# Ordering the three products of each projection chunk by kind: hybrid attention and retention block with a mixture of experts, Trainium2

## The chip, the cores and the metric

The kernel runs on one core of one Trainium2 chip. The metric is device time in microseconds (us) from the first to the last instruction of an execution, with what lies around it, as the median of several executions. The engines are PE (TensorE, matrix products), PEld (its weight loads, which overlap the products), DVE (VectorE), ACT (ScalarE), POOL (GpSimd) and SP (SyncE, which issues most transfers).

## What is computed

One trunk layer for 256 latent tokens and 256 context tokens of width 2048, all in float32. The part that matters here is the combined input projection, whose seven groups of columns feed two families of heads, and the output projection:

```python
u_lat = modulate(rms_norm(h_lat, norm_mix_w[layer]), mod_lat[0], mod_lat[1])
u_ctx = modulate(rms_norm(h_ctx, norm_mix_w[layer]), mod_ctx[0], mod_ctx[1])
k_na, v_na, k_ret, v_ret, q_na, q_ret, g_ret = jnp.split(u_lat @ w_in[layer], LAT_SPLITS, axis=-1)
ck_na, cv_na, ck_ret, cv_ret = [to_heads(a) for a in jnp.split(u_ctx @ w_in[layer][:, :KV_COLS], CTX_KV_SPLITS, axis=-1)]
...
mix_lat = jnp.concatenate([from_heads(na), retention_output(ret, g_ret, ret_gn_w[layer])], axis=-1) @ w_out[layer]
h_lat = h_lat + mod_lat[2] * mix_lat
u2_lat = modulate(rms_norm(h_lat, norm_ffn_w[layer]), mod_lat[3], mod_lat[4])
h_lat = h_lat + mod_lat[5] * expert_choice_ffn(u2_lat, w_router[layer], w_gate[layer], w_up[layer], w_down[layer])
```

`expert_choice_ffn` routes 32 tokens to each of 16 experts, whose weights are 403 MB in all.

## The kernel before

**Stages.** First the modulation vectors and the projection of the first two blocks, interleaved; then the other projection blocks, with attention, retention and the rest of the modulation woven between them; then the output projection; then routing; then the 16 experts one after the other, their weights streamed from memory.

**Projection blocks.** Columns are projected in 14 blocks of 512 (`BLOCKS`, L30), numbered b = 0 to 13: kn, qn, vn, kn, qn, vn for the attention heads, then kr, qr, vr, gr, kr, qr, vr, gr for retention (n is neighbourhood, r is retention; k, q, v, g are keys, queries, values, gate). Blocks 14 to 17 are the output projection (`NB` is 14, `NO` is 4). Each block sums over 16 chunks k of 128 rows of its weights. A block has 4 tiles t where it serves 512 tokens (k and v) or 4 heads (qn), otherwise 2 (`tiles_of`, L66). A tile's sum stays in one PSUM bank (`bank_of`, L82: banks 0 to 3 for most blocks; block 1 puts two tiles each in banks 4 and 5; blocks 14 and 16 use 2 and 3).

**Split operands.** To get float32 accuracy from the fp32r format, weights and activations are each split into an upper part (rounded) and a lower part (the rest). Three products are summed: upper by upper, upper activations by lower weights, lower activations by upper weights. `split` on ACT (L971) copies the upper weights of a chunk into `whl[.., 0, :]` and counts `hi_split`; `split` on DVE (L1288) subtracts to give the lower weights in `whl[.., 1, :]` and counts `lo_split`. `whl` holds three chunks: ACT may not write chunk n + 3 until PE has counted chunk n in `chunk_used`. The activations of chunk k are split once, beside the first block that reads them: upper by ACT (`uh` at L1060 with `uh_ok`, in the output projection `mh` at L1071 with `mh_ok`), lower by DVE (`ul` at L1431 with `ul_ok`, `ml` at L1435 with `ml_ok`).

**Order on PE.** `project(b, k)` (L540) waits for the chunk's lower weights, and in blocks 0 and 14 for the lower activations of chunk k (these come last of their kind), then goes through the tiles; for each tile it issues the three products in a row, all into the tile's bank. Its matmuls are L559, L560, L561 in the blocks kn and qn (weights stationary) and L563, L564, L565 in the others (activations stationary). The last three chunks of block 17 are done tile by tile (`tiles` is given).

**Banks at a block's start.** At k = 0 a tile waits until the tile that had its bank before has been copied out (`wait_evacuated`, L360; `before`, L367). Even tiles are copied by ACT (L981, L983, L1002), odd tiles by DVE (L1299, L1301, L1317). DVE works strictly in the order written; at the end of a block its copies stand behind the split of a later chunk and often behind a step of the modulation sums (`mod_multiply`, L1271). In the last chunk of a block each tile counts `tile_done` when its sum is complete, so that its copy can start while PE works on the next tile.

**After the projections.** Weight transfers of the experts are issued by SP (L454); past the first six buffers each waits for PE to finish with a buffer (`moe_used`).

Of the kernel before, what the change touches and what calls it, by code (L numbers as in the profile page):

```python
# [15 lines left out]
KC = D // P  # L16
# [14 lines left out]
NB = len(BLOCKS)  # L31
# [29 lines left out]
def is_direct(b):  # L61

    return b < NB and BLOCKS[b][0] in ("kn", "qn")


def tiles_of(b):  # L66


    return 4 if b < NB and (BLOCKS[b][0][0] in "kv" or is_direct(b)) else 2


def place(b, k):

    return 2 * k + b if b < PAIRED else CHUNKS * b + k
# [7 lines left out]
def bank_of(b, t):  # L82

    if b == 1:
        return 4 + t % 2
    return t + (2 if b >= NB and (b - NB) % 2 == 0 else 0)


def query_cols(b, t):

    return slice(SEQ * (t // 2), SEQ * (t // 2) + SEQ) if b == 1 else slice(0, SEQ)
# [76 lines left out]
def build(nc, x, x_cols, cond, w_mod_a, w_mod_b, b_row, w_in, rpb, w_out,  # L168
# [3 lines left out]
    def at(name, kib, shape, dt=F32):  # L172
        return nc.alloc_sbuf_tensor_at(name, [P, *shape], dt, offset=16512 + int(kib * 1024))
# [26 lines left out]
    part = at("part", 156, [2, 512])  # L200
# [79 lines left out]
    def sem(name):  # L280
        return es.enter_context(nc.semaphore(name))
# [22 lines left out]
    u_aff, uh_ok, ul_ok = sem("u_aff"), sem("uh_ok"), sem("ul_ok")  # L304
    hi_split, lo_split, chunk_used, tile_done = sem("hi_split"), sem("lo_split"), sem("chunk_used"), sem("tile_done")
# [9 lines left out]
    mh_ok, ml_ok = sem("mh_ok"), sem("ml_ok")  # L315
# [20 lines left out]
    for n, item in enumerate(items):  # L336
        kind, b, q = item
# [22 lines left out]
    def wait_evacuated(eng, b, t):  # L360
        if b >= NB:
            eng.wait_ge(h_ready, 2 * (b - NB) + t + 1)
        else:
            eng.wait_ge(ev_dve if t % 2 else ev_act, n_even[b] + t // 2 + 1)

    last_user = {}
    before = {}  # L367
# [137 lines left out]
    def _(pe):  # L505
        mm = nc.tensor.matmul
# [33 lines left out]
        def project(b, k, tiles=None):  # L540

            cidx = place(b, k)
            if b == 0:
                pe.wait_ge(ul_ok, k + 1)
            if b == NB:
                pe.wait_ge(ml_ok, k + 1)
            pe.wait_ge(lo_split, cidx + 1)
            wh, wl = whl[:, cidx % (AHEAD + 1), 0, :], whl[:, cidx % (AHEAD + 1), 1, :]
            hi, lo = (uh, ul) if b < NB else (mh, ml)
            for t in range(tiles_of(b)) if tiles is None else tiles:  # L550
                if k == 0 and before[b, t]:
                    wait_evacuated(pe, *before[b, t])
                ps = bank[bank_of(b, t)][:, :]
                cols = slice(P * t, P * t + P)
                if is_direct(b):
                    n = SEQ if BLOCKS[b][0] == "qn" else 2 * SEQ
                    to = ps[:, query_cols(b, t)] if BLOCKS[b][0] == "qn" else ps
                    shared = b == 1
                    mm(to, wh[:, cols], hi[:, k, 0:n], start=k == 0 and not (shared and t >= 2), stop=False)  # L559
                    mm(to, wl[:, cols], hi[:, k, 0:n], start=False, stop=False)  # L560
                    last = mm(to, wh[:, cols], lo[:, k, 0:n], start=False, stop=k == KC - 1 and not (shared and t < 2))  # L561
                else:
                    mm(ps, hi[:, k, cols], wh, start=k == 0, stop=False)  # L563
                    mm(ps, hi[:, k, cols], wl, start=False, stop=False)  # L564
                    last = mm(ps, lo[:, k, cols], wh, start=False, stop=k == KC - 1)  # L565
                if t == tiles_of(b) - 1:
                    last.then_inc(chunk_used, 1)
                elif k == KC - 1:
                    last.then_inc(tile_done, 1)

        def turn_tile(b, t):

# [91 lines left out]
        def pair(k):  # L664

            for b in range(PAIRED):
                project(b, k)
# [22 lines left out]
        for i in range(1, MOD_BEFORE):  # L690
            mod_item(i, 0)
            mod_item(i, 1)
            if i >= 2:
                pair(2 * i - 2)
            mod_item(i, 2)
            mod_item(i, 3)
            project(0, 2 * i - 1)
            mod_sums(i)
            project(1, 2 * i - 1)
# [84 lines left out]
        for t in range(2):  # L784
            last = mm(bank[5][:, E * t:E * t + E], lpart[:, P * t:P * t + P], stack[:, 0:E], start=True, stop=True)
        last.then_inc(r_pe, 1)
        pe.wait_ge(r_dve, 2)
        for t in range(2):
            last = nc.tensor.transpose(bank[0][0:E, P * t:P * t + P], aff[:, t, :], ident)
# [7 lines left out]
        for i in range(2):  # L797
            for t in range(2):
                last = nc.tensor.transpose(bank[1][:, E * (2 * i + t):E * (2 * i + t) + E],
                                           affT[0:16, 1 + i, P * t:P * t + P], ident[0:16, 0:16])  # L800
# [4 lines left out]
        for t in range(2):  # L805
            srcs = [(ones_b, eq_b[:, 0, :])] * (t == 1) + [(tri_b, eq_b[:, t, :]), (ones_b, gt_b[:, 0, :]), (ones_b, gt_b[:, 1, :])]
            for i, (l, r) in enumerate(srcs):
                last = mm(bank[4][:, E * t:E * t + E], l[:, :], r, start=i == 0, stop=i == len(srcs) - 1)
        last.then_inc(r_pe, 1)
        pe.wait_ge(r_dve, 5)  # L810
        for t in range(2):
            srcs = [(ones_b, sel_b[:, 0, :])] * (t == 1) + [(tri_b, sel_b[:, t, :])]
            for i, (l, r) in enumerate(srcs):
                last = mm(bank[5][:, E * t:E * t + E], l[:, :], r, start=i == 0, stop=i == len(srcs) - 1)
# [967 lines left out]
```

## Time and profile before

| | us |
|---|---|
| median of 3 runs | 1712.52 |
| lowest and highest | 1711.59, 1713.84 |
| the profiled execution | 1712.32 |
| its span, first to last instruction | 1710.5 |

Busy shares of the span: PE 84%, PEld 50%, DVE 41%, ACT 20%, POOL 6%. The projections fill the time up to 752 us, with PE busy nearly throughout; the experts fill it from about 775 us, with the transfers busy throughout. A matmul's start is exact while its end is modelled, so the distance between the starts of two matmuls is the thing to read for speed, and idle time in front of one (in brackets) for a wait.

### The profile page before, as it was taken

The page shows a single profiled execution, that of the slowest core. Times are in us where ns is not written, and L with a number is a line of the kernel's source. Part 1 is how long each engine was busy: PE and PEld are TensorE (multiplying, and loading weights), DVE is VectorE, ACT ScalarE, POOL GpSimd, SP SyncE. Part 2 cuts the span into 40 slices and gives each one's busy share as a digit, 9 for nine tenths or more (in the row PEclk, how much of TensorE's full clock was granted, in tenths as well). Part 3 has the DMA queues.
Part 4 walks back from the last instruction along what each step waited for, and adds up shares of the span by engine and source line. Part 5 has one row for each costly group of instructions (what it writes and reads, how often), then busy time and mean ns, then how long its engine had stood idle before and what let it go on. Part 6 is the DMA issues. An engine that isn't in the chain of part 4 may idle for free.

```text
span 1710.5 us, 19406 instructions
## 1 busy us (share of the span) xinstructions
PE 1438.3 (84%) x7868; PEld 851.9 (50%) x7868; DVE 707.6 (41%) x1157; ACT 338.1 (20%) x584; POOL 101.0 (6%) x82
## 2 busy tenths in 40 slices
PE   8999999999999999979677677866877776777776
PEld 6668788777887777754223232321432222332212
DVE  4446777777767776662122032201212220321123
ACT  3333343233333245550000000000000000000001
POOL 0000000014312240000000000000000000000001
PEclk8999999999999999988888798788788887988787
DMA  9996658656646755589999999999999999999995
GB/s 397 420 419 215 223 199 313 231 193 255 234 172 225 287 203 178 178 357 374 428 428 428 427 428 427 428 428 427 427 428 428 428 428 427 427 429 427 426 427 242
DMA packets 54963, 593.02 MB, mean 347 GB/s; under 512 B 6232, under 2 KB 6360, under 8 KB 7136
## 3 DMA queue, kind: packets, MB, share of 16 engines
q1 hardware_dynamic: 53568, 585.13, 84.0%
q10 hardware_dynamic: 1312, 6.68, 1.0%
q8 instruction: 64, 1.05, 0.2%
q14 instruction: 19, 0.16, 0.0%
HBM read 589.69 MB, written 2.10 MB: 346 GB/s over the span
## 4 chain that ended last, share of the span: by engine, by line
PE 50%; DMA 43%; DVE 3%; issue 1%; ACT 1%; POOL 0%; DVEq 0%; POOLq 0%; SPq 0%; ACTq 0%
DMA ring_b<-in_w_down 19%; DMA ring_b<-in_w_up 17%; PE bank L563 8%; PE bank L565 7%; PE bank L564 7%; DMA ring<-in_w_up 5%; PE bank L892 4%; PE bank L848 3%; PE bank L559 3%; PE bank L560 2%; PE bank L561 2%; PE bank L515 2%; PE bank L829 2%; DMA ring<-in_w_down_last 1%; PE bank L820 1%
## 5 line engine op out<-in xcount | busy, mean ns | idle before, releaser
L1288 DVE TENSOR_TENSOR whl<-ring,whl 128x512 fp32r<-128x512 f32 x276 | 206.9, 752 | 139.6 <-ACT whl L971 138.6
L892 PE MATMUL bank<-ring,xg 128*32 128x512 f32 x1280 | 184.3, 711 | 86.5 <-DMA ring<-in_w_up 57.7
L971 ACT ACTIVATE whl<-ring 128x512 fp32r<-128x512 f32 x276 | 173.2, 629 | 274.3 <-PE bank L565 219.2
L563 PE MATMUL bank<-whl,uh 128*128 128x512 f32 x512 | 206.8, 404 | 6.1 <-DVE tmp L1317 1.9
L565 PE MATMUL bank<-whl,ul 128*128 128x512 f32 x512 | 199.9, 390 | 0.0
L564 PE MATMUL bank<-whl,uh 128*128 128x512 f32 x512 | 199.6, 390 | 0.0
L1617 DVE COPY gup<-bank 128x512 f32<-128x512 f32 x32 | 22.1, 692 | 412.1 <-PE bank L892 412.1
L892 PEld LDWEIGHTS bank<-ring,xg 128*32 128x32 f32 x1280 | 39.8, 121 | 216.2 <-DMA ring<-in_w_up 94.4
L1271 DVE SCALAR_TENSOR_TENSOR part<-ring,csT,part 128x1024 f32<-128x1024 f32 x104 | 141.7, 1363 | 0.1
L1181 ACT ACTIVATE gup<-bank 128x512 f32<-128x512 f32 x32 | 18.7, 597 | 619.3 <-PE bank L892 619.3
L829 PE MATMUL bank<-yy,gcur 128*128 128x512 f32 x256 | 121.2, 628 | 13.1 <-DVE yy L1569 13.1
L848 PE MATMUL bank<-ring,hT 128*32 128x512 f32 x720 | 110.0, 771 | 16.9 <-DVE hT L1622 14.5
L1569 DVE TENSOR_TENSOR yy<-bank,m 128x512 f32<-128x512 f32 x64 | 39.8, 684 | 192.1 <-PE bank L848 186.1
L563 PEld LDWEIGHTS bank<-whl,uh 128*128 128x128 f32 x512 | 96.4, 188 | 29.8 <-issue 4.4
L892 PE MATMUL bank<-ring_c,xg 128*32 128x512 f32 x496 | 72.2, 708 | 45.4 <-DMA ring_c<-in_w_up 36.0
L565 PEld LDWEIGHTS bank<-whl,ul 128*128 128x128 f32 x512 | 96.1, 188 | 20.6
L564 PEld LDWEIGHTS bank<-whl,uh 128*128 128x128 f32 x512 | 96.5, 188 | 19.1 <-issue 0.5
L1577 DVE TENSOR_TENSOR h<-h,bank 128x512 f32<-128x512 f32 x128 | 86.2, 686 | 23.2 <-PE bank L829 23.2
L829 PEld LDWEIGHTS bank<-yy,gcur 128*128 128x128 f32 x256 | 49.7, 200 | 91.7 <-issue 52.9
L559 PE MATMUL bank<-uh,whl 128*128 128x512 f32 (+1 forms) x256 | 91.0, 355 | 1.8 <-DVE ul L1431 1.3
L560 PE MATMUL bank<-uh,whl 128*128 128x512 f32 (+1 forms) x256 | 86.4, 337 | 0.0
L561 PE MATMUL bank<-ul,whl 128*128 128x512 f32 (+1 forms) x256 | 86.2, 337 | 0.0
(236 smaller groups left out, 1557.4 us busy)
## 6 DMA issues: line engine op xcount, KB each, us to landing
ring<-in_w_gate SPq DMA_DIRECT2D x49, 2048.0 KB, 23.5
ring<-in_w_down SPq DMA_DIRECT2D x45, 2048.0 KB, 25.9
ring<-in_w_mod_b SPq DMA_DIRECT2D x63, 1024.0 KB, 5.7
ring<-in_w_up SPq DMA_DIRECT2D x31, 2048.0 KB, 24.8
ring<-in_w_in SPq DMA_DIRECT2D x53, 1024.0 KB, 5.0
ring_b<-in_w_up SPq DMA_DIRECT2D x16, 2048.0 KB, 26.7
ring_c<-in_w_up SPq DMA_DIRECT2D x16, 2048.0 KB, 20.0
ring_b<-in_w_down SPq DMA_DIRECT2D x15, 2048.0 KB, 27.3
```

The source lines that it names most:

```text
L559: mm(to, wh[:, cols], hi[:, k, 0:n], start=k == 0 and not (shared and t >= 2), stop=False)
L560: mm(to, wl[:, cols], hi[:, k, 0:n], start=False, stop=False)
L561: last = mm(to, wh[:, cols], lo[:, k, 0:n], start=False, stop=k == KC - 1 and not (shared and t < 2))
L563: mm(ps, hi[:, k, cols], wh, start=k == 0, stop=False)
L564: mm(ps, hi[:, k, cols], wl, start=False, stop=False)
L565: last = mm(ps, lo[:, k, cols], wh, start=False, stop=k == KC - 1)
L829: mm((bank[cb] if t else bank[6 + cb % 2])[:, :], gcur[:, P * t:P * t + P], yy[:, cb, :], start=True, stop=True).then_inc(comb, 1)
L848: last = mm(bank[cb][32 * quad:32 * quad + 32, :], hT[:, r, :], w[:, r % 2, 512 * cb:512 * cb + 512], start=r < 4, stop=r >= 4)
L892: last = mm(bank[2 * m + half][32 * kk:32 * kk + 32, :], xg[:, 4 * j + kk, CAP * ei:CAP * ei + CAP], w[:, kk, 512 * half:512 * half + 512] ...
L971: a(whl[:, cidx % (AHEAD + 1), 0, :], slot_buf(slot[n])[:, 512 * (k % 4):512 * (k % 4) + 512], ACT.Copy).then_inc(hi_split, 1)
L1271: ins = v.scalar_tensor_tensor(out=acc, in0=w, scalar=csT[:, k, 0:1], in1=acc, op0=ALU.mult, op1=ALU.add)
L1288: v.tensor_tensor(whl[:, cidx % (AHEAD + 1), 1, :], slot_buf(slot[n])[:, 512 * (k % 4):512 * (k % 4) + 512], whl[:, cidx % (AHEAD + 1), 0, ...
```

## The change

In every chunk but the last of a block, and but the last three of block 17, PE now issues the upper by upper product of all tiles first, then the product with the lower activations of all tiles, then that with the lower weights of all tiles. Before each kind it waits only for that kind's operands: `hi_split` (with `uh_ok` or `mh_ok` in blocks 0 and 14), then `ul_ok` or `ml_ok` in these two blocks, then `lo_split`. At k = 0 the wait for a tile's bank stands before its upper by upper product. Chunk 15 (and what goes tile by tile) keeps three products per tile, with the lower weights last, behind all waits. `chunk_used` is still counted by the last matmul of the chunk.

```diff
--- before.py
+++ after.py
@@ -540,33 +540,59 @@
         def project(b, k, tiles=None):
 
             cidx = place(b, k)
-            if b == 0:
-                pe.wait_ge(ul_ok, k + 1)
-            if b == NB:
-                pe.wait_ge(ml_ok, k + 1)
-            pe.wait_ge(lo_split, cidx + 1)
             wh, wl = whl[:, cidx % (AHEAD + 1), 0, :], whl[:, cidx % (AHEAD + 1), 1, :]
             hi, lo = (uh, ul) if b < NB else (mh, ml)
-            for t in range(tiles_of(b)) if tiles is None else tiles:
-                if k == 0 and before[b, t]:
-                    wait_evacuated(pe, *before[b, t])
+
+            def product(t, part):
+
                 ps = bank[bank_of(b, t)][:, :]
                 cols = slice(P * t, P * t + P)
+                w = wl if part == 2 else wh
+                act_ = lo if part == 1 else hi
                 if is_direct(b):
                     n = SEQ if BLOCKS[b][0] == "qn" else 2 * SEQ
                     to = ps[:, query_cols(b, t)] if BLOCKS[b][0] == "qn" else ps
-                    shared = b == 1
-                    mm(to, wh[:, cols], hi[:, k, 0:n], start=k == 0 and not (shared and t >= 2), stop=False)
-                    mm(to, wl[:, cols], hi[:, k, 0:n], start=False, stop=False)
-                    last = mm(to, wh[:, cols], lo[:, k, 0:n], start=False, stop=k == KC - 1 and not (shared and t < 2))
+                    return mm(to, w[:, cols], act_[:, k, 0:n], start=part == k == 0 and not (b == 1 and t >= 2),
+                              stop=part == 2 and k == KC - 1 and not (b == 1 and t < 2))
+                return mm(ps, act_[:, k, cols], w, start=part == k == 0, stop=part == 2 and k == KC - 1)
+
+            def wait_part(part):
+
+                if part == 0:
+                    pe.wait_ge(hi_split, cidx + 1)
+                    if b == 0:
+                        pe.wait_ge(uh_ok, k + 1)
+                    if b == NB:
+                        pe.wait_ge(mh_ok, k + 1)
+                elif part == 1:
+                    if b == 0:
+                        pe.wait_ge(ul_ok, k + 1)
+                    if b == NB:
+                        pe.wait_ge(ml_ok, k + 1)
                 else:
-                    mm(ps, hi[:, k, cols], wh, start=k == 0, stop=False)
-                    mm(ps, hi[:, k, cols], wl, start=False, stop=False)
-                    last = mm(ps, lo[:, k, cols], wh, start=False, stop=k == KC - 1)
-                if t == tiles_of(b) - 1:
-                    last.then_inc(chunk_used, 1)
-                elif k == KC - 1:
-                    last.then_inc(tile_done, 1)
+                    pe.wait_ge(lo_split, cidx + 1)
+
+            mine = list(range(tiles_of(b)) if tiles is None else tiles)
+            if k == KC - 1 or tiles is not None:
+                for part in range(3):
+                    wait_part(part)
+                for t in mine:
+                    if k == 0 and before[b, t]:
+                        wait_evacuated(pe, *before[b, t])
+                    for part in range(3):
+                        last = product(t, part)
+                    if t == tiles_of(b) - 1:
+                        last.then_inc(chunk_used, 1)
+                    elif k == KC - 1:
+                        last.then_inc(tile_done, 1)
+                return
+            for part in range(3):
+                wait_part(part)
+                for t in mine:
+                    if part == k == 0 and before[b, t]:
+                        wait_evacuated(pe, *before[b, t])
+                    last = product(t, part)
+            last.then_inc(chunk_used, 1)
 
         def turn_tile(b, t):
 
```

## Rows read from the trace of the kernel before

**Rows 1.** Busy time by stage: us, then each engine with its instructions, TensorE's granted clock, DMA share.

```profile
140.00:244.00 104.00, 103.51 (x458) 81.92 (x457) 76.90 (x119) 36.61 (x68) 0.00 (x0) 1.00 0.60 217
...
800.00:1690.00 890.00, 661.35 (x3879) 244.05 (x3872) 169.64 (x296) 31.85 (x54) 0.00 (x0) 0.83 1.00 426
```

**Rows 2.** Busy time in two stretches around the end of routing; columns as in group 1.

```profile
772.00:776.00 4.00, 4.00 (x32) 2.93 (x31) 2.12 (x6) 0.00 (x0) 0.00 (x0) 0.76 0.23 90
...
780.00:784.00 4.00, 4.00 (x36) 2.41 (x36) 1.86 (x6) 0.00 (x0) 0.00 (x0) 1.00 0.99 426
```

**Rows 3.** PE's waits: waiting line, releaser, us in total, times, longest.

```profile
PE bank L563 <- DVE ml L1435: 2.8, 3, 1.4
...
PE bank L563 <- DVE tmp L1317: 1.9, 3, 1.6
...
PE bank L563 <- DVE vv L1317: 1.9, 2, 1.5
...
PE bank L559 <- DVE ul L1431: 1.3, 2, 1.1
...
PE bank L559 <- DVE kT L1299: 0.4, 1, 0.4
...
PE bank L563 <- DVE qT L1301: 0.2, 1, 0.2
```

**Rows 4.** Timeline, first chunk of block 6 and start of its second: start, us, instruction.

```profile
314.83 1.28 DVE L1317 COPY vv<-bank 128x512 f32<-128x512 f32 x2
314.88 0.39 PE L563 MATMUL bank<-whl,uh 128*128 128x512 f32 x1
...
315.56 0.50 PE L563 MATMUL bank<-whl,uh 128*128 128x512 f32 x1
315.90 0.39 PE L564 MATMUL bank<-whl,uh 128*128 128x512 f32 x1
...
317.29 0.39 PE L564 MATMUL bank<-whl,uh 128*128 128x512 f32 x1
317.52 0.39 PE L565 MATMUL bank<-whl,ul 128*128 128x512 f32 x1
317.74 0.39 PE L563 MATMUL bank<-whl,uh 128*128 128x512 f32 x1
```

**Rows 5.** Timeline, start of block 4 (matmuls of 256 columns).

```profile
244.14 0.28 PE L559 MATMUL bank<-uh,whl 128*128 128x256 f32 x1
...
244.35 1.28 DVE L1299 COPY kT<-bank 128x512 f32<-128x512 f32 x2
...
245.09 0.39 PE L559 MATMUL bank<-uh,whl 128*128 128x256 f32 x1 [0.43 <-DVE kT L1299]
```

**Rows 6.** Timeline, start of block 13, its second tile.

```profile
610.16 1.29 DVE L1317 COPY vv<-bank 128x512 f32<-128x512 f32 x2
610.91 0.50 PE L563 MATMUL bank<-whl,uh 128*128 128x512 f32 x1 [1.53 <-DVE vv L1317]
```

**Rows 7.** Timeline, block 0: its first chunk, then its chunk 14.

```profile
34.37 0.50 PE L559 MATMUL bank<-uh,whl 128*128 128x512 f32 x1 [0.27 <-DVE ul L1431]
...
127.48 0.63 ACT L1060 ACTIVATE uh<-xnT 128x512 fp32r<-128x512 f32 x1
...
128.15 0.69 DVE L1431 TENSOR_TENSOR ul<-xnT,uh 128x512 fp32r<-128x512 f32 x1 [0.28 <-ACT uh L1060]
...
128.89 0.50 PE L559 MATMUL bank<-uh,whl 128*128 128x512 f32 x1 [1.07 <-DVE ul L1431]
```

**Rows 8.** Timeline, block 14: the gating on DVE and the transposes that need it.

```profile
666.31 1.22 DVE L1383 TENSOR_TENSOR pb<-pb,gg 128x1024 f32<-128x1024 f32 x1
...
667.59 1.10 PE L650 MATMUL bank<-small,pb 128*128 128x128 f32 x8 [0.40 <-DVE pb L1383]
```

**Rows 9.** Busy time around the one slow clock stretch of the projections; columns as in group 1.

```profile
616.50:620.30 3.80, 2.03 (x9) 0.74 (x8) 3.80 (x3) 0.78 (x2) 3.64 (x4) 1.00 0.45 132
620.30:623.70 3.40, 3.40 (x9) 2.66 (x9) 2.93 (x5) 1.55 (x2) 0.97 (x1) 0.50 0.88 320
```

## The prediction

> **What bounds the kernel now.** I read the busy time by stage first. In the projections (the stretch from 140 to 244 us stands for them) PE is busy 103.5 of 104 us at the full granted clock while the transfers have a share of 0.60; with the experts, from 800 us, the transfers have a share of 1.00 [rows 1]. So PE sets the end of the projections, and memory that of the experts. The two are in series: after routing the transfers lie nearly idle (0.23) until PE frees the first buffer, and run without a gap from 780 us on [rows 2]. A microsecond won or lost by PE before 752 us should therefore move the end by one microsecond.
>
> Then I read PE's waits. The change is about waiting for operands, so the reader should look for `whl` there, the lower weights: it is not among PE's longest waits. What PE waits for in the projections is the lower activations twice in block 0 (1.3 us) and three times in block 14 (2.8 us), and seven times a bank that DVE has not copied out yet (tmp 3, vv 2, kT 1, qT 1), 4.4 us together [rows 3]. The timeline of a chunk gives the pace: matmuls of 512 columns start 0.23 us apart (317.29, 317.52, 317.74 in [rows 4]); over many of them it is 0.227, which is what (317.74 - 315.90) / 8 = 0.230 shows with its few jitters. The step from 317.52 to 317.74 crosses from one chunk to the next and holds a wait for `lo_split`: 0.22 us. A wait that is long satisfied costs nothing.
>
> **Part 1: later waits for the lower weights.** There is nothing to win, as PE has no stall of weight on them. Each reordered chunk gets one more wait between matmuls (two more in blocks 0 and 14). I take it at zero, from the chunk boundary just named. From above it is bounded by the lengthening of the matmul step behind a wait that is only just satisfied: 315.56 to 315.90 is 0.34 where 0.227 is usual, 0.11 more [rows 4]. From below it can't give anything, as nothing is waited for. 18 blocks have 15 such chunks each, less two in block 17: 268 chunks. The cover is the slack of the splits. DVE splits a chunk's lower part while PE is one or two chunks before it.
>
> **Part 2: order of banks and operands.** Before, three matmuls in a row go to one bank; now each goes to another. Before there is already one bank change in three matmuls, from the third of a tile to the first of the next, and it has the same pace (317.52 to 317.74: 0.22; within a tile, 317.29 to 317.52: 0.23) [rows 4]. That boundary also changes the stationary operand. I take zero.
>
> **Part 3: block 0.** At its chunk 14 PE waits 1.07 us for `ul`, until 128.89. `uh` is there at 127.48 + 0.63 = 128.11, so the upper products can start at 128.15, 0.74 us earlier; four of them last 0.91 us, to 129.06, by when `ul` is ready (128.15 + 0.69 = 128.84). Gain 0.74. At the very first chunk PE idles 0.27 us for `ul` and `uh` is there before it: gain 0.25. Nothing later in the first stage holds PE, so both should pass: **-1.0**. From below (gain lost) it is 0.
>
> **Part 4: block 14.** Three waits for `ml`. The upper products of a chunk (2 tiles, 2 x 0.227 = 0.45 us) would now run inside each wait. But DVE's own queue paces this place. After chunk 8 PE waits 0.40 us for the gated values, which DVE finishes at 667.53, and goes on with the transposes at 667.59 [rows 8]. DVE's chain up to there (moments, normalisation, gate) doesn't wait for chunks 5 to 8. PE arrives 0.45 us earlier and waits 0.45 us longer. I take **0**; at best 0.45 gained.
>
> **Part 5: the banks at k = 0.** This is where the change costs. Tile t used to need its bank 3t matmuls after the block's start; now it needs it t matmuls after. The copies don't come earlier: they hang on the block before and on DVE's queue. A wait that ended at a given time still ends then, but fewer matmuls lie in front of it.
>
> - Second tile binding. At block 13 DVE begins to copy at 610.16, and PE takes the bank at 610.91 after 1.53 us idle [rows 6]. Before, three matmuls ran ahead of that wait, now one does. The other two come after it: 2 x 0.227 = 0.45 us. The same holds in blocks 8, 9, 11, 12 and 5, all of them among the seven waits of [rows 3]: six blocks, 6 x 0.454 = 2.7.
> - Fourth tile binding. Block 6 starts at 314.88. DVE copies its two tiles in 1.28 us from 314.83, until 316.11; with 0.05 us to PE (the gap also at 128.84 to 128.89 in [rows 7]) the fourth bank is free at 316.16, 1.28 us after the start. Before, the tile was due after 9 matmuls (2.04 us) and found it free. Now tile 2 waits until 0.68 after the start (its copy takes 0.68 of the pair), takes a step of 0.34, the third follows at 1.02, and the fourth waits until 1.28 instead of 1.25. With its own lengthened step and 8 more matmuls the chunk ends at 1.28 + 0.34 + 8 x 0.227 = 3.43. Before it was 317.74 - 314.88 = 2.86: +0.57 [rows 4]. Block 3 has the same pattern. Block 4 has matmuls of 256 columns, 0.12 us each (half the width): the second copy ends at 244.35 + 1.28 = 245.63, so the fourth tile starts at 245.68, 1.54 us after 244.14; with its lengthened step (0.11) and 9 x 0.12 the chunk ends at 2.73. Before, the second tile starts at 0.95 and the same step with 9 x 0.12 behind it gives 2.14: +0.59 [rows 5]. Three blocks, +1.7.
> - Blocks 2, 7, 10 and 14 to 17 find their banks free, or wait only at their first tile, which is unchanged.
>
> Sum 2.7 + 1.7 = **+4.4**. Every copy is set off by PE's work before the block, so I see no chain that would swallow these. PE is at full pace again behind each stall.
>
> **Sum.** 4.4 - 1.0 = +3.4 us. The profiled execution took 1712.3; that gives 1715.7, and from the median of 1712.5 it is 1715.9. I say 1716.0, with some weight on the clock below.
>
> **Clock.** Once in the projections the granted clock falls to its lower level: after PE idled 1.74 us in front of a modulation sum, the stretch from 620.30 to 623.70 is at 0.50 [rows 9]. 3.4 us at half speed cost about 1.7. Idle gaps of 1.5 us, as in [rows 6], were followed by no fall. The change lengthens that gap to about 2.0 us, and a similar one at block 11. So further falls are possible; the existing one may also go, since everything moves.
> The Trainium skill, page "TensorE: Matmul & The Clock Gate", section "A second HAM failure mode: psum-queue depth-cycling", speaks against this change: a kernel that goes round its PSUM banks and idles briefly between groups lets the clock swing between its levels. By that rule nine block starts could each lose the clock, an estimated 15 us with the 1.7 above, where the sum has none; the trace agrees only in part, with seven bank stalls and one fall, behind a longer gap.
>
> **The rivals.**
> - A, the sum as it stands, clock as before: 1716.0, with 0.7 either way from copies that come some tenths earlier or later. As the bound of 0.2% lies at 3.4 us, half of this case is above it. Chance 0.45.
> - B, one or two more clock falls at the lengthened gaps: +1.7 each, 1717.7 to 1719.4. For: the new gaps are longer than the one that was followed by a fall. Against: shorter ones weren't. 0.27.
> - C, part is swallowed or the old fall goes: 1.7 less (the clock), or the 1.4 us of three two-tile starts hidden behind DVE: 1714.3 to 1714.6. For: DVE is behind at blocks 9, 11 and 13. Against: its lag starts from PE's work. 0.19.
> - D, faster: the pace of 0.227 isn't the columns alone. 512 columns at 2.4 GHz are 0.213 us. If the 14 ns came from accumulating into the bank of the matmul before, changing banks each time would take them back on 2148 reordered matmuls of 512 columns: 29 us, 1687. It decides from 1.6 ns per matmul, where it outweighs the 3.4. Against it: the bank change within the old order has the same pace. 0.05.
> - E, the added waits aren't free: 268 x 0.11 = 29 us at worst, 1745. Against it: the satisfied wait at the chunk boundary. 0.04.
>
> That the change doesn't do what it says would show as unchanged triplets; the code leaves no doubt of the order.
>
> **Numbers.** Slower by over 0.2% (about what a measurement of this kernel can tell from no change): half of A, B and E: 0.23 + 0.27 + 0.04 = 0.54. Within 0.2%: half of A and C, 0.41. Faster 0.05. The range must leave out at most 0.2: D and E go (0.09), and with them the ends of B and C; from 1712.9 (C with both of its parts) to 1719.5 (B with two falls).
>
> **What would show it.** In the profile of the changed kernel: the waits for banks (tmp, vv, kT, qT) about 4 us longer in total, now with a second wait (fourth tile) at blocks 3, 4 and 6; the wait for `ul` in block 0 gone or below 0.2; the end of the projections near 755 us instead of 752; a pace of 0.227 throughout; and the expert stage unchanged in length. The prediction is wrong if the pace changes at all, if a step grows at the waits inside a chunk, or if the start of a block costs other than 0.45 to 0.57.

## The result, and the profile after

The changed kernel took 1716.81 us (median of 8 executions, 1714.64 to 1719.88) against 1711.83 for the kernel before on the same chips (8 executions): 5.0 us more, a ratio of 1.003 with a 95% interval of 1.0021 to 1.0039. It is slower, clear of noise, and the time lies inside the predicted range, 0.8 us above the predicted 1716.0. Its profiled execution took 1717.3 us with a span of 1715.5. The forecast was counted from a median of 1712.5 for the kernel before, which is 0.7 above what it took here; as a difference it was +3.5, against +5.0 measured (3.6 to 6.7 by the interval).

PE's waits in the changed kernel (waiting line, releaser, us in total, times, longest), the lines that answer to [rows 3]; L557 and L555 are now the matmuls with activations and with weights stationary, L1343, L1325 and L1327 the copies of a bank by DVE:

```profile
PE bank L557 <- DVE vv L1343: 3.1, 3, 2.0
...
PE bank L557 <- DVE ml L1461: 2.0, 2, 1.4
...
PE bank L557 <- DVE tmp L1343: 1.5, 3, 0.6
...
PE bank L607 <- issue: 1.2, 1, 1.2
...
PE bank L555 <- DVE kT L1325: 0.7, 1, 0.7
PE bank L557 <- DVE qT L1327: 0.7, 1, 0.7
PE bank L555 <- ACT uh L1086: 0.4, 1, 0.4
...
PE bank L555 <- DVE vv L1343: 0.3, 1, 0.3
```

The bank waits (vv, tmp, kT, qT) are 6.3 us in place of 4.4, and there are nine of them instead of seven: blocks 3 and 6 have joined. The total grew by 1.9 us and not by the 4 that was forecast, because the longest wait for `tmp`, 1.6 us at block 11, is 0.3 here (on this below). The wait for `ul` is gone, replaced by 0.4 us for `uh`. In the reordered chunks no wait for the lower weights is listed. There is one in the last three chunks of block 17, which go tile by tile: 0.2 us (`whl` L1314 in the same list), where the step is 0.57 us and was 0.47 before.

The chunk of [rows 4], first of block 6, in the changed kernel (timeline: start, us, engine, line, instruction, idle before it):

```profile
315.96 1.28 DVE L1343 COPY vv<-bank 128x512 f32<-128x512 f32 x2
316.01 0.39 PE L557 MATMUL bank<-whl,uh 128*128 128x512 f32 x1
...
316.70 1.09 PE L557 MATMUL bank<-whl,uh 128*128 128x512 f32 x3 [0.30 <-DVE vv L1343]
...
317.63 1.07 PE L557 MATMUL bank<-whl,ul 128*128 128x512 f32 x4
...
318.54 1.75 PE L557 MATMUL bank<-whl,uh 128*128 128x512 f32 x7
```

DVE's copies stand where they stood, 0.05 us before the block. The second tile starts 0.69 us after the block, as before; but then three matmuls had been done, and now only one. Inside the row of three, the fourth tile starts at 317.30, 1.29 us after the block and 0.05 after its bank has been copied out (317.25): this is the second wait of the forecast, which had 1.28, though it is too short to be listed as idle time. The three kinds are to be seen: upper by upper of four tiles, then four with `ul`, then four with the lower weights, which the trace calls `whl` like the upper ones (the first four of the row of seven).

The start of block 13, to be held against [rows 6]:

```profile
613.04 1.29 DVE L1343 COPY vv<-bank 128x512 f32<-128x512 f32 x2
613.78 0.50 PE L557 MATMUL bank<-whl,uh 128*128 128x512 f32 x1 [1.97 <-DVE vv L1343]
```

From copy to matmul it is 0.74 us, as before (0.75); the idle time is 1.97 where it was 1.53. That is the two matmuls that no longer run ahead of the wait.

The shift of the changed kernel against before can be followed from chunk to chunk: the start of a chunk's first matmul in one trace less that in the other. What it grows by at each block's first chunk, in two executions of the changed kernel:

| block | predicted | first | second |
|---|---|---|---|
| 3 | 0.57 | 0.61 | 0.63 |
| 4 | 0.59 | 0.59 | 0.58 |
| 5 | 0.45 | 0.47 | 0.45 |
| 6 | 0.57 | 0.57 | 0.61 |
| 8 | 0.45 | 0.43 | 0.44 |
| 9 | 0.45 | 0.47 | 0.47 |
| 11, with its chunks up to 10 | 0.45 | 0.0 | -0.4 |
| 12 | 0.45 | 0.45 | 0.49 |
| 13 | 0.45 | 0.54 | 0.45 |
| blocks 2, 7, 10, 15 to 17, each over all its chunks | 0 | within 0.2 | within 0.1 |

Without block 11 both sum to 4.1 us. The projections end at 756.4 us (start of the last matmul) against 751.8 in before. From there to the end it is 959.1 us against 958.7. Over all the traces of this document that last stretch takes from 957.7 to 962.1 us, in no order that fits the edits, so what PE loses in the projections is passed on to the end, but one execution can't show it to better than some us. The second execution shows as much: its block starts cost the same 4.1 us, and yet its projections end at 753.6, since the slow clock stretch of [rows 9] is missing in it (the part on the clock below).

### The profile page after: what moved, and what is told of

Its sections match the earlier page's. It is cut to its first block, busy times and chain, and to the rows that moved or that the text cites. A ratio compares the mean times of both kernels' runs of the same rounds, so it can differ in the third digit from the quotient of the medians.

```text
span 1715.5 us, 19429 instructions
## 1 busy us (share of the span) xinstructions
PE 1442.8 (84%) x7868; PEld 849.6 (50%) x7868; DVE 706.2 (41%) x1157; ACT 338.1 (20%) x584; POOL 101.0 (6%) x82
## 3 DMA queue, kind: packets, MB, share of 16 engines
q8 instruction: 64, 1.05, 0.2%
## 4 chain that ended last, share of the span: by engine, by line
PE 50%; DMA 43%; DVE 3%; issue 2%; ACT 1%; POOL 0%; DVEq 0%; ACTq 0%; POOLq 0%; SPq 0%
PE bank L557 23%; DMA ring_b<-in_w_down 19%; DMA ring_b<-in_w_up 19%; PE bank L555 7%; DMA ring<-in_w_up 4%; PE bank L918 4%; PE bank L874 4%; PE bank L515 2%; DMA ring<-in_w_down_last 2%; PE bank L855 1%; PE bank L846 1%; PE bank L667 1%; PE bank L651 1%; PE bank L639 1%; PE bank L618 1%
## 5 line engine op out<-in xcount | busy, mean ns | idle before, releaser
L557 PE MATMUL bank<-whl,uh 128*128 128x512 f32 x1024 | 280.8, 399 | 7.3 <-DVE vv L1343 3.1
L1314 DVE TENSOR_TENSOR whl<-ring,whl 128x512 fp32r<-128x512 f32 x276 | 208.0, 756 | 145.2 <-ACT whl L997 144.3
L557 PEld LDWEIGHTS bank<-whl,uh 128*128 128x128 f32 x1024 | 191.1, 189 | 50.9 <-DVE vv L1343 4.6
L557 PE MATMUL bank<-whl,ul 128*128 128x512 f32 x512 | 147.0, 392 | 0.0
L555 PE MATMUL bank<-uh,whl 128*128 128x256 f32 (+1 forms) x512 | 112.4, 346 | 1.5 <-DVE kT L1325 0.7
L557 PEld LDWEIGHTS bank<-whl,ul 128*128 128x128 f32 x512 | 97.0, 189 | 20.9
L555 PEld LDWEIGHTS bank<-uh,whl 128*128 128x128 f32 x512 | 81.6, 190 | 25.6 <-issue 7.4
L937 PEld LDWEIGHTS bank<-small,gup 128*128 128x128 f32 x512 | 72.9, 230 | 9.4 <-ACT gup L1207 9.4
L937 PE MATMUL bank<-small,gup 128*128 128x32 f32 x512 | 74.4, 311 | 3.3 <-ACT gup L1207 3.2
L557 PE MATMUL bank<-whl,mh 128*128 128x512 f32 x256 | 73.6, 399 | 0.5 <-ACT mh L1097 0.3
```

The source lines that it names most:

```text
L555: return mm(to, w[:, cols], act_[:, k, 0:n], start=part == k == 0 and not (b == 1 and t >= 2), stop=part == 2 and k == KC - 1 and not (b = ...
L557: return mm(ps, act_[:, k, cols], w, start=part == k == 0, stop=part == 2 and k == KC - 1)
L937: last = mm(bank[4][:, CAP * i:CAP * i + CAP], gup[:, i // 4, P * (i % 4):P * (i % 4) + P], stack, start=True, stop=True)
L1314: v.tensor_tensor(whl[:, cidx % (AHEAD + 1), 1, :], slot_buf(slot[n])[:, 512 * (k % 4):512 * (k % 4) + 512], whl[:, cidx % (AHEAD + 1), 0, ...
```

## The experiments

Each kernel is given as its edit to the changed kernel's `project`, unless said otherwise. All were timed beside the kernel before, and each left the trace of one execution. "Shift" means the same as above: how much later a chunk starts than in the trace of before.

**Chunk 0 as before, everything else changed.**

```diff
-            if k == KC - 1 or tiles is not None:
+            if k == KC - 1 or tiles is not None or (k == 0 and b > 0):
```

> The change as it is, but chunk 0 of the blocks after block 0 keeps three products per tile, so that banks are needed as late as before; 17 of the 268 chunks differ from the changed kernel. Bank theory (the cost is the earlier need of banks at a block's start): the 4.1 us that the changed kernel's trace adds at eight block starts go, the 0.7 us won at chunk 14 of block 0 stay: 0.7 us faster than before, 1711.1 against 1711.8. Rival, the order of the banks or the added waits cost in every chunk: 251 of the 268 are still there, so nearly all of the +5 us stays, about 1716.5. Rival, only the clock: the gaps at the block starts are as before, so falls as often as before, 1711 to 1713.

Measured: 1710.67 us (12 executions) against 1711.86; ratio 0.9995, 0.9986 to 1.0003. The whole loss is gone with 17 of 268 reordered chunks, and the block starts add nothing to the shift (0.05 us at most, blocks 7 and 11 aside, of which more below). PE's bank waits are those of before again, but for the 1.6 us for `tmp` at block 11:

```profile
PE bank L557 <- DVE vv L1343: 1.9, 2, 1.5
...
PE bank L555 <- DVE kT L1325: 0.4, 1, 0.4
PE bank L557 <- DVE tmp L1343: 0.3, 2, 0.2
...
PE bank L557 <- DVE qT L1327: 0.2, 1, 0.2
```

The profiled execution took 1713.2, above the median: behind the transposes of block 14 its clock is low for 6.8 us, which costs it 3.2.

**Chunk 0 alone changed.**

```diff
-            if k == KC - 1 or tiles is not None:
+            if k == KC - 1 or tiles is not None or k > 0 or b == 0:
```

> The other half alone: only chunk 0 of the blocks after block 0 is reordered, all other chunks, block 0 too, keep three products per tile. Bank theory: +4.1 us at eight block starts and none of the gain in block 0, with the changed kernel's clock falls on top as often as there: +4 to +6 us, 1716 to 1718. Rival, cost per reordered chunk: 16 chunks of 268, +0.3 us, 1712.1.

Measured: 1716.72 us (5 executions); ratio 1.0036, 1.0023 to 1.0049. 17 chunks carry the whole loss (the expectation says 16). Together with the kernel before it this settles where the time goes: undoing the chunks at the block starts removes it, doing them alone brings it. In the trace the block starts cost what they cost in the changed kernel, but for block 8 with 1.24; there the next kernel, in the old order, has 1.04 as well, so that excess isn't the order's.

**Block 0 alone changed.**

```diff
-            if k == KC - 1 or tiles is not None:
+            if k == KC - 1 or tiles is not None or b > 0:
```

> Only block 0 is reordered (15 chunks). Its chunk 14 should start on the upper activations, 0.66 to 0.74 us earlier than before, and all else be as before: 0.7 us faster, 1711.1. If the gain is lost before the end of the projections, 1711.8. Against the first run of this call it tells the price of reordering chunks 1 to 14 of all other blocks: the bank theory says the two are equal within 0.5 us.

Measured: 1710.61 us (11 executions); ratio 0.9996, 0.9987 to 1.0005. The median is 1.2 us below before, but the interval holds 1, so the gain isn't shown by the time alone. It equals the first kernel's 1710.67, so the reordering of chunks 1 to 14 in all later blocks is worth nothing that can be measured, in either direction. In the ten traces with block 0 reordered its chunk 14 takes 0.63 to 0.68 us off the shift. There is more at the first chunk. From the start of the split of the first upper activations to the start of block 2 it is 104.41 us in before and 103.17 to 103.36 in these ten: block 0 gains 1.05 to 1.24 us in all.

**A wait before every product.** On top of the first kernel of this section:

```diff
                 for t in mine:
+                    pe.wait_ge(hi_split, cidx + 1)
                     if part == k == 0 and before[b, t]:
```

> As the first kernel of this call, with one more wait, for the upper weights (long satisfied by then), before every product of the reordered chunks: some 2350 added waits in place of 251. Theory that a satisfied wait is free: the same time as the first kernel, 1711.1, and 0.227 us from matmul to matmul. Rival, a wait costs PE or blocks the next weight load: with 0.11 us each it would be over 250 us slower, with 0.01 us each 24 us.

Measured: 1712.9 us (12 executions); ratio 1.001, 1.0 to 1.0019. The trace of this kernel in block 6, and below it the changed kernel's at the same place (several matmuls merged to a row; the distance of the starts is the pace):

```profile
318.98 1.98 PE L557 MATMUL bank<-whl,uh 128*128 128x512 f32 x8
320.80 1.07 PE L557 MATMUL bank<-whl,ul 128*128 128x512 f32 x4
321.70 1.52 PE L557 MATMUL bank<-whl,uh 128*128 128x512 f32 x6
```

```profile
318.54 1.98 PE L557 MATMUL bank<-whl,uh 128*128 128x512 f32 x8
320.36 1.07 PE L557 MATMUL bank<-whl,ul 128*128 128x512 f32 x4
321.26 1.98 PE L557 MATMUL bank<-whl,uh 128*128 128x512 f32 x8
```

Twelve matmuls take 2.72 us in both, 0.227 each, with a wait in front of each or not. The projections end at 752.6 us, in the first kernel at 752.3. From block 2 to the end of block 13 the shift changes by -1.59 us in both. So a satisfied wait costs nothing where PE is busy. The median lies 2.2 us above the first kernel's, and why was not found: the profiled execution takes 962.1 us from the projections to the end (959.2 in the first kernel), but at 1716.5 it is far above its own median and can't speak for it.

This holds for a busy PE only. In blocks 0 and 14 the changed code has four waits in front of the first product where before has two, and this can be seen where PE stands still until the lower activations are written. In the kernel with chunk 0 alone changed, block 0 begins so:

```profile
34.33 0.69 DVE L1457 TENSOR_TENSOR ul<-xnT,uh 128x512 fp32r<-128x512 f32 x1 [0.28 <-ACT uh L1086]
...
35.28 0.47 PE L555 MATMUL bank<-uh,whl 128*128 128x512 f32 x1 [0.47 <-DVE ul L1457]
```

From the end of `ul` to the matmul it is 0.25 us, where before has 0.05 ([rows 7]: 128.84 to 128.89). The six traces that keep the old order in block 0 or in block 14 with the new code all show 0.25 to 0.4 at such a place. The two more waits are the only difference in front of this product; that they are the cause was not tested by itself.

**Tiles in the order in which banks come free.** On top of the kernel with block 0 alone changed:

```diff
+                if k == 0 and b > 1:
+                    mine.sort(key=lambda t: (before[b, t] or (0, t))[0] * 4 + (0, 2, 1, 3)[t])
                 for t in mine:
                     if k == 0 and before[b, t]:
                         wait_evacuated(pe, *before[b, t])
                     for part in range(3):
                         last = product(t, part)
-                    if t == tiles_of(b) - 1:
+                    if t == mine[-1] and (tiles is None or t == tiles_of(b) - 1):
                         last.then_inc(chunk_used, 1)
```

> Block 0 reordered as in the third kernel of the last call, all other chunks three products per tile, but chunk 0 of the blocks from 2 on goes through its tiles in the order in which their banks come free: 0, 2, 1, 3 in blocks 3 to 6, and 2, 3, 0, 1 in blocks 8, 10 and 12. Bank theory, the other way round: what PE idles in the trace of before at the starts of blocks 4, 5, 8, 12 (0.43, 0.18, 0.42, 0.41) and 10 (1.02) goes, and some eight steps lengthened by 0.11: 3.3 us, with the 0.7 of block 0 4.0 us faster than before, 1707.9. If the gains are swallowed by the later waits of the transposes for GpSimd's rotary embedding, only the 0.7 is left: 1711.1.

Measured: 1706.76 us (6 executions) against 1711.81; ratio 0.9966, 0.9954 to 0.9979. This beats both kernels. Its waits for vv are untouched, those for kT, qT and gg are gone. Some 1.1 of the 5.0 us isn't the order of tiles but block 0. (In the trace the projections end 6.3 us earlier, of which 1.5 are the slow stretch of [rows 9], missing here.)

```profile
PE bank L557 <- DVE vv L1345: 1.9, 2, 1.5
...
PE bank L557 <- DVE tmp L1345: 0.7, 2, 0.6
```

The largest single gain is at block 10, whose tile 0 used to wait 1.05 us for ACT; the shift falls there by 1.3:

```profile
486.15 0.48 PE L557 MATMUL bank<-whl,uh 128*128 128x512 f32 x1
...
486.72 0.59 ACT L1030 ACTIVATE gg<-bank 128x512 f32<-128x512 f32 x1
```

PE is half a microsecond into the block when ACT begins the copy it used to wait for, since the tiles whose banks have long been free go first.

**Two chunks of a tile at once, in the blocks with two tiles.** On top of that kernel, in the loop over blocks:

```diff
-                if b < NB + NO - 1 or k < KC - LAST:
+                if b in (9, 11, 13) and k < 2:
+                    project(b, 0, (k,))
+                    project(b, 1, (k,))
+                elif b < NB + NO - 1 or k < KC - LAST:
                     project(b, k)
```

> As the kernel before it in this call, and in blocks 9, 11 and 13 tile 0 does chunks 0 and 1 before tile 1 begins, so that tile 1's bank is needed 6 matmuls after the block's start and not 3. Bank theory: 0.45 at block 9, 0.68 at block 13, nothing at block 11, whose stall gives way to the wait for the rotary embedding: 1.1 us faster than that kernel, 1706.8.

Measured: 1705.54 us (5 executions, 1704.92 to 1706.73); ratio 0.9964, 0.9951 to 0.9977: 6.3 us less than before, 1.2 less than the kernel before it, though their intervals overlap. In the two traces the projections end at the same 745.5 us, but at the start of block 2 this one was 1.1 behind the other, so it won that much more after it; blocks 9 and 13 give 0.62 and 0.63 (expected 0.45 and 0.68), block 11 nothing, as expected. The start of block 13:

```profile
605.65 1.29 DVE L1348 COPY vv<-bank 128x512 f32<-128x512 f32 x2
...
606.48 0.48 PE L557 MATMUL bank<-whl,uh 128*128 128x512 f32 x1 [0.91 <-DVE vv L1348]
```

0.91 us idle for the same bank, where before has 1.53 and the changed kernel 1.97, with six, three and one matmul ahead of the same copy. The steps of 0.62 and 0.44 us answer to three and two matmuls (3 x 0.227 = 0.68, 2 x 0.227 = 0.45).

**Block 14 alone changed.**

```diff
-            if k == KC - 1 or tiles is not None:
+            if k == KC - 1 or tiles is not None or b != NB:
```

> Only block 14 is reordered. My step said 0: PE comes 0.45 us earlier to the transposes that wait for the gated values, and waits 0.45 longer: 1711.8, with chunk 9 of block 14 starting as in before. Clock theory, formed from the traces since: all three kernels that reorder block 14 show the clock at half for 3.4 us from 665 to 673, and none of the three that don't; the longer idle right behind a 1.39 us stall brings that on, and it costs 1.6 us: 1713.4, with a slow clock stretch near 665 us in the trace.

Measured: 1713.49 us (11 executions); ratio 1.0007, 0.9997 to 1.0016. In its trace there is no slow clock stretch near 665 us, PE idles 0.87 us in front of the transposes, and chunk 9 starts where it did against chunks 1 to 4 (within 0.1 us). So block 14 is worth 0 in this execution, and the clock theory (the longer idle in front of the transposes brings on a slow clock stretch) found no support in this trace. The median is where that theory had put it (1713.4), but its interval holds 1, so it can't tell.

**Filling the idle time.** The changed kernel with

```diff
+                if b == NB and k == 8:
+                    for _ in range(3):
+                        mm(bank[5][:, 0:P], ones[:, :], ones[:, :], start=True, stop=True)
                 if prev in RET_BLOCKS and k == 8:
                     ret_turn(RET_BLOCKS[prev])
```

> The changed kernel with three matmuls of no use (128 columns, 0.23 us each, into a bank not in use) put in front of the transposes of block 14, where PE idles 0.87 us in its trace. Clock theory: PE idles 0.2 us there, the slow clock stretch near 673 us is gone, and the end of the projections comes 1.6 us sooner: 1715.1 against 1716.7. Rival, the fall comes from elsewhere or by chance: as the changed kernel, 1716.7.

Measured: 1715.27 us (12 executions); ratio 1.0021, 1.0012 to 1.0029; no slow stretch near 673 us, and PE idles 0.2 us in front of the transposes. Since the changed kernel had not run beside it, three more were run on one chip: the changed kernel with block 14 left out of the reordering, the changed kernel itself, and this one again.

```diff
-            if k == KC - 1 or tiles is not None:
+            if k == KC - 1 or tiles is not None or b == NB:
```

> The changed kernel, with block 14 left at three products per tile. Clock theory (reordering block 14 lengthens the idle of PE behind a 1.39 us stall from 0.40 to 0.87 us and so brings on a slow clock stretch there in most executions): 1.5 us faster than the changed kernel of this call, no slow stretch between 660 and 680 us. If block 14 is worth 0, as my step had it: the two are equal.

> The changed kernel once more, on the same chip as its two variants: 1716.8, 5.0 us above before. Its trace shows whether the slow clock stretch near 673 us comes again; by the clock theory it does in most executions.

> The changed kernel with the three matmuls of no use in front of the transposes of block 14, once more, beside the changed kernel itself: by the clock theory 1.5 us faster than it (1715.3), with no slow stretch near 673 us; by chance alone equal.

Measured, 11 executions each, against 1711.57: without block 14 1715.49 (1.0019, 1.0010 to 1.0027); the changed kernel 1715.86 (1.0029, 1.0020 to 1.0039); with the filling 1714.97 (1.0018, 1.0010 to 1.0027). The order is the expected one, the differences (0.4 and 0.9 us) are not clear of noise, and smaller than expected. What the clock did after the transposes, in the changed kernel's first execution and then in its second (us, then each engine with its instructions, granted clock, DMA share, GB/s):

```profile
669.00:673.00 4.00, 3.12 (x15) 1.68 (x15) 3.15 (x6) 1.08 (x3) 0.00 (x0) 0.99 0.08 31
673.00:677.00 4.00, 4.00 (x11) 3.15 (x12) 1.92 (x4) 2.01 (x5) 0.00 (x0) 0.58 0.37 119
```

```profile
669.00:673.00 4.00, 3.44 (x16) 2.28 (x17) 2.94 (x7) 2.15 (x5) 0.00 (x0) 1.00 0.03 12
673.00:677.00 4.00, 4.00 (x19) 3.30 (x18) 2.71 (x7) 2.80 (x6) 0.00 (x0) 1.00 0.73 250
```

PE gets 11 matmuls done in 4 us instead of 19 when the clock is low; the same program does either. Counted over all traces, a slow stretch followed those transposes in 3 of the 5 with block 14 reordered and nothing filled in, in neither of the 2 with the filling, and in none of the 6 with block 14 in its old order (before, and five kernels here). It cost 1.6 us in the changed kernel and 3.2 in the two others, where it lasted 6.8 us. That points at the longer idle time, but it is few traces, and the times don't settle it: by these costs the kernel without block 14 should have won more than 0.4.

## Why the prediction was right

**How much of it was luck.** The mechanism was right and is shown. The absolute time came out 0.8 us off in part because the base of 1712.5 was 0.7 too high. In the traces the priced parts sum to 2.9 us (4.1 at the banks, 1.2 won in block 0) and not to 3.4. The other 2 us of the measured 5.0 are shown by no time; the traces point to the clock, where the forecast had 0.1. So it said somewhat too much for the parts and probably too little for the clock.

**What bounds the kernel.** Right: PE through the projections, memory after; a shift at the end of the projections went through to the end (4.6 us of it, 5.0 in the span).

**Parts 1 and 2, waits and order, at zero.** Right. The pace stayed at 0.227 in every kernel, with the banks changing after each matmul and with ten times as many waits. Rivals D and E are out. The zero for the waits holds only where PE is busy: behind a wait that held it, the new code's added waits went with 0.2 us in blocks 0 and 14, and with 0.1 at the end of block 17.

**Part 3, block 0.** Right, with 1.05 to 1.24 us for the 1.0 forecast, though its two terms were off in opposite directions: 0.64 instead of 0.74 at chunk 14. The upper products start there at 128.43, 0.15 us after `uh` is written, where I had taken 0.05:

```profile
127.65 0.63 ACT L1086 ACTIVATE uh<-xnT 128x512 fp32r<-128x512 f32 x1
...
128.31 0.69 DVE L1457 TENSOR_TENSOR ul<-xnT,uh 128x512 fp32r<-128x512 f32 x1 [0.28 <-ACT uh L1086]
128.43 1.16 PE L555 MATMUL bank<-uh,whl 128*128 128x512 f32 x4 [0.43 <-ACT uh L1086]
```

The first chunk gave 0.5 instead of 0.25. The split of the first upper activations begins up to 1.2 us apart between executions, whatever the kernel, but counted from there the first matmul is at 0.89 to 0.90 us in all reordered kernels (before 1.41), and the chunks that follow are ahead by the same 0.5 (in three traces by 0.34 to 0.42).

**Part 4, block 14, at zero.** Right as to the order of work. PE finds its lower activations late as before and then waits longer for the gate:

```profile
668.72 0.73 PE L557 MATMUL bank<-whl,ml 128*128 128x512 f32 x2 [1.39 <-DVE ml L1461]
...
669.52 1.22 DVE L1409 TENSOR_TENSOR pb<-pb,gg 128x1024 f32<-128x1024 f32 x1
...
670.79 1.09 PE L676 MATMUL bank<-small,pb 128*128 128x128 f32 x8 [0.88 <-DVE pb L1409]
```

0.88 in place of the 0.40 of [rows 8]. That the longer idle could itself cost something, through the clock, is what this part left out.

**Part 5, banks.** This is the step that carried the sum, and it held: eight of nine starts cost what was worked out, 4.1 us measured for 3.98 forecast. The ninth failed. I wrote that no chain would swallow these costs; at block 11 one did:

```profile
538.88 1.28 DVE L1343 COPY tmp<-bank 128x512 f32<-128x512 f32 x2
...
539.62 0.50 PE L557 MATMUL bank<-whl,uh 128*128 128x512 f32 x1 [0.30 <-DVE tmp L1343]
```

```profile
546.92 1.40 PE bank L557 x6
548.32 1.16 issue
549.48 0.63 PE bank L607 x4
```

(The second is the chain that ended last: start, us, what.) The bank stall is only 0.30 us here, and 1.16 us come a few chunks later, where the transposes of block 10's keys wait for the rotary embedding on GpSimd:

```profile
547.75 1.63 POOL L1707 TENSOR_TENSOR tmp<-tmp,ropet 128x512 f32<-128x512 f32 x1
...
549.48 0.63 PE L607 MATMUL bank<-small,tmp 128*128 128x128 f32 x4 [1.16 <-issue]
```

GpSimd starts from block 10's banks, not from block 11's chunks; a PE that is held at the start of the block waits less there, and one that isn't waits more. In the four kernels with chunk 0 of block 11 as before and tiles in order, PE idles 0 us at the start of the block and 1.52 to 1.55 later, in the changed kernel 0.30 and 1.16. In before's own trace the stall of 1.62 hid that wait wholly, and I read the one without asking what stood behind it. The stall itself was a feature of that one execution: none of those four has it. Block 7 shows the same: 1.6 us lost there to a slow clock in the changed kernel came back as the 1.59 us wait for the rotary embedding vanished.

**Clock.** The number is case A's, but B's mechanism had more to it than the forecast allowed. Low clock in the projections of the changed kernel: from 382.8 (swallowed, as just told), 614.9 (where before has its own from 620.3) and 673.0 (1.6 us, paid). In its second execution there is none at all, though the idle of 1.97 us at block 13 was there. The stretch at 614.9, and the same place in the second execution:

```profile
614.90:618.30 3.40, 3.40 (x10) 2.63 (x9) 1.91 (x3) 0.94 (x2) 0.00 (x0) 0.50 0.88 304
```

```profile
615.40:618.80 3.40, 3.40 (x17) 2.82 (x16) 2.49 (x3) 2.61 (x5) 0.00 (x0) 1.00 0.87 306
```

Six traces have that idle of 1.97 us (the kernels with the block starts reordered). In four of them the clock fell within 1.2 us after it, in two it didn't; it fell there in none of the seven traces with a shorter idle, though in two of those (before is one) it fell at 620 to 621, behind an idle of 1.8 us. By block 13's end such a fall costs 1.3 us (first execution against second). At block 11, the other place of rival B, the idle didn't lengthen, and no clock fell. The fall at block 7 has nothing to do with the change: nine of the thirteen traces have it, with and without the new order.

So the 4.6 us of shift in the first trace are 4.1 at the banks, less 1.2 in block 0, with 0.7 by which this execution began block 0 later, 1.6 for the clock at block 14, and together -0.6 elsewhere (the low clock of the one trace for that of the other, and small steps in blocks 15 to 17). An estimate of the clock's share in the median, from the counts and costs here: 4/6 of 1.3, and 3/5 of the 2.7 that the three falls at block 14 cost on average, less 2/7 of the 1.5 that before's own fall costs, 2.1 us. It fits the 2 us that are missing, but it rests on few traces, and leaving block 14 out won only 0.4; the clock's share is not shown by a time.

## What to carry over

When an order of work on one engine is turned from "all of a tile, then the next" to "one kind for all tiles", look at what the tiles need at their first touch: banks are needed as many instructions earlier as were moved behind them, and each bank that a slower engine frees just in time turns that into a stall, at full price unless a later wait that hangs on something else was due anyway. The waits that the new order was made for were not there; a list of waits says so before anything is built. The gain lay in the same place with the opposite sign: begin a block with the tiles whose banks are already free, and give the others more work ahead of them (here 5.0 to 6.3 us, with the 1.2 of block 0 in it).

## What the runs showed of the hardware

A wait that is already satisfied costs nothing on a busy PE: twelve matmuls with a wait in front of each take 2.72 us, as they do without. Where PE had been held, four waits in place of two went with 0.25 us instead of 0.05 from the release to the matmul. Four banks in turn and one bank three times in a row run at the same pace, 0.227 us per matmul of 512 columns. The granted clock fell to half for 3.4 or 6.8 us at different places in executions of one and the same program, and a fall was followed by loss only where PE had no later wait to absorb it: 1.6 us at block 7 came back, 1.6 and 3.2 us at block 14 did not.
